# ScalarE's function tables loaded by the program, with logarithm and exponential taken from one set

## The diff under test

The program now loads ScalarE's tables itself. A counter holds the name of the set that was loaded last, and `load_tables` loads another only if the name differs. Four sets are used: one with logarithm and exponential, one with sigmoid and tanh, one with silu and one with gelu. With loads in the program the compiler puts in none. The functions are called with the same operands and the same semaphores as before.

```diff
@@ -321,7 +321,18 @@
     cnt.next("dve_bank")
 
 
+LOG_EXP, SIGMOID_TANH, SILU, GELU = ("natural_log_exp_and_others", "sigmoid_and_others", "silu_and_others",
+                                    "gelu_and_others")
+
+
+def load_tables(act, cnt, name):
+    if cnt["table set"] != name:
+        act.preload_act_table_set(name)
+        cnt["table set"] = name
+
+
 def inverse_root_scalar(act, cnt, sem, k, ap, width, eps):
+    load_tables(act, cnt, LOG_EXP)
 
     first = k.root_banks[cnt.next("root_bank") - 1]
     parts = [ap] if len(ap.shape) == 2 else [ap[:, c, :] for c in range(ap.shape[1])]
...
@@ -391,6 +403,7 @@
 
 
 def cond_stage_scalar(act, cnt, sem, k):
+    load_tables(act, cnt, SILU)
 
     act.wait_ge(sem.act_bank_free, BANKS + cnt["act_bank"])
     act.wait_ge(sem.cond_cleared, 1)
...
@@ -779,14 +794,17 @@
 def hgrn_gates_scalar(act, cnt, sem, k, l, step):
 
     if step < 4:
+        load_tables(act, cnt, SIGMOID_TANH)
         act.activation(k.hk[:, step, :], k.p[:, ZF + step, :], ACT.Sigmoid, scale=-1.0)
     elif step == 4:
+        load_tables(act, cnt, SIGMOID_TANH)
         act.activation(k.lbd[:, :], k.lbdiff[:, :], ACT.Sigmoid).then_inc(sem.act_done, 1)
         act.wait_ge(sem.act_done, cnt.next("act_done"))
         act.activation(k.p[:, ZF:ZF + 4, :], k.p[:, ZF:ZF + 4, :], ACT.Sigmoid).then_inc(sem.gates_ready, 1)
         act.wait_ge(sem.gates_ready, cnt.next("gates_ready given"))
     elif step == 5:
         hgrn_silu_scalar(act, cnt, sem, k, l)
+    load_tables(act, cnt, LOG_EXP)
 
 
 def lower_bound_vector(dve, cnt, sem, k):
...
@@ -1345,6 +1366,8 @@
     for step in range(steps[0], steps[1]):
         c, func = PROJECT_STEPS[step]
         rows = IN_G if c == NG else P
+        if func == ACT.Sigmoid:
+            load_tables(act, cnt, SIGMOID_TANH)
         act.wait_ge(sem.act_bank_filled, cnt.next("act_bank"))
         bank = k.bank["act"][(cnt["act_bank"] - 1) % BANKS]
         act.activation(k.p2[0:rows, c, :], bank[0:rows, 0:SEQ], func).then_inc(sem.act_bank_free, 1)
...
@@ -1809,6 +1834,7 @@
 
 
 def nsa_prepare_scalar(act, cnt, sem, k, l):
+    load_tables(act, cnt, GELU)
     act.wait_ge(sem.blocks_zeroed, cnt.next("blocks_zeroed"))
     for kind in range(2):
         act.wait_ge(sem.act_bank_filled, cnt.next("act_bank"))
...
```

## The program it belongs to

```python
def rms_norm(x, w):            # before every mixer and every feed-forward, and inside the mixers
    y = xf * lax.rsqrt(jnp.mean(xf * xf, axis=-1, keepdims=True) + EPS)
...
def first_block(...):          # per layer
    ...                        # silu(c) @ w_ada; differential attention: softmax
    # gated recurrence: sigmoid of the forget gates, silu of the output gate, head norm
    return (jax.nn.silu(gate) * val) @ w_down          # conv_ffn
...
def rwkv7_mixer(...):
    log_w = -jax.nn.softplus(-(w0 + jnp.tanh(zw) @ w2)) - 0.5
    decay = jnp.exp(-jnp.exp(log_w.astype(f32)))
    a = jax.nn.sigmoid(a0 + za @ a2)
    g = jax.nn.sigmoid(zg) @ g2
    kk = kk * lax.rsqrt(jnp.maximum(jnp.sum(kk * kk, axis=-1, keepdims=True), 1e-12))
...
def nsa_compress(...):
    return jax.nn.gelu(flat @ w1, approximate=False) @ w2
...
def peer_ffn(...):             # per token and head: 16 experts
        gate = jax.nn.softmax(score, axis=-1)
        h = jnp.einsum('thkd,td->thk', u_tab[expert], zb).astype(jnp.float32)
        act = (gate * jax.nn.gelu(h, approximate=False)).astype(zb.dtype)
        return jnp.einsum('thk,thkd->td', act, v_tab[expert])
```

## Where the time went without the edit

| | before |
|---|---|
| median of 3 runs | 4257.3 us (4249.45 to 4267.22) |
| profiled execution: time / span | 4262.26 us / 4260.5 us |
| TensorE matmul busy | 3551.4 us (83%) |
| VectorE busy | 1856.8 us (44%) |
| GpSimd busy | 1203.9 us (28%) |
| ScalarE busy | 891.1 us (21%) |
| mean granted TensorE clock | 0.952 |
| chain of waits, shares | PE 52%, DMA 15%, issue 13%, POOL 11%, DVE 4%, ACT 3% |

### Its profile

The page is one execution under the profiler, slowest core; times in us unless marked ns, Lnnn a source line. Parts: engine busy times, 40 slices in busy tenths (PEclk is TensorE's granted clock), DMA queues, the critical chain, the costliest instruction groups (busy, mean ns, idle before and its releaser), DMA issues.

```text
span 4260.5 us, 38201 instructions
## 1 busy us (share of the span) xinstructions
PE 3551.4 (83%) x14180; PEld 2189.8 (51%) x14180; DVE 1856.8 (44%) x4250; ACT 891.1 (21%) x2038; POOL 1203.9 (28%) x1091
## 2 busy tenths in 40 slices
PE   7989899999978989997987666678997897766667
PEld 3457344444567877885772222226885783222223
DVE  1046223301162413444466666652543546666664
ACT  2053111101141102004322112111201612112112
POOL 0002000000020000000057777772000017777775
PEclk8999899999969999998999999999898999999999
DMA  5248122222203444224379999995224159999997
GB/s 182 72 131 264 45 74 79 94 74 79 72 9 119 136 133 137 69 50 120 109 289 375 357 357 374 358 390 205 71 56 114 50 190 346 366 354 367 371 373 316
DMA packets 424975, 823.15 MB, mean 193 GB/s; under 512 B 25504, under 2 KB 290902, under 8 KB 424535
## 3 DMA queue, kind: packets, MB, share of 16 engines
q0 software_dynamic: 147744, 538.77, 33.6%
q1 hardware_dynamic: 268238, 271.76, 20.4%
q10 hardware_dynamic: 8808, 10.17, 1.0%
HBM read 819.54 MB, written 4.22 MB: 193 GB/s over the span
## 4 chain that ended last, share of the span: by engine, by line
PE 52%; DMA 15%; issue 13%; POOL 11%; DVE 4%; ACT 3%; SPq 1%; ACTq 0%; DVEq 0%; POOLq 0%
PE bank L1183 11%; DMA main<-in_peer_v,ints 9%; PE bank L513 7%; POOL main L2450 6%; PE bank L1263 5%; PE bank L1336 5%; PE bank L2229 5%; DMA scratch<-in_peer_v,ints 5%; POOL scratch L2450 4%; PE bank L1149 2%; PE bank L2086 2%; PE bank L1502 2%; PE bank L2193 2%; PE bank L862 1%; PE bank L2106 1%
## 5 line engine op out<-in xcount | busy, mean ns | idle before, releaser
L2229 PE MATMUL bank<-main,scratch 128*128 128x512 f32 x1196 | 592.8, 621 | 253.7 <-DMA main<-in_peer_v,ints 237.0
L2229 PEld LDWEIGHTS bank<-main,scratch 128*128 128x128 f32 x1196 | 207.9, 192 | 635.6 <-issue 390.9
L2229 PE MATMUL bank<-scratch 128*128 128x512 f32 x788 | 385.5, 613 | 166.7 <-DMA scratch<-in_peer_v,ints 158.7
L2450 POOL DMA_INDIRECT main<-in_peer_u,ints x308 | 343.6, 1116 | 590.0 <-DVE ints L2343 495.7
L2419 DVE CUSTOM_DVE_ANT_0 main<-main 128x1024 f32<-128x1024 f32 x308 | 375.2, 1225 | 286.1 <-DMA main<-in_peer_u,ints 284.4
L1183 PE MATMUL bank<-main,ring 128*128 128x512 f32 (+1 forms) x1408 | 459.4, 490 | 11.2 <-ACT main L497 11.2
L1336 PE MATMUL bank<-xreg,ring 128*128 128x256 f32 (+1 forms) x1760 | 401.8, 387 | 10.4 <-DVE xreg L1304 10.4
L2290 ACT ACTIVATE scratch<-tables,scratch 128x128 f32<-128x128 f32 x496 | 180.7, 396 | 988.2 <-PE bank L2229 671.7
L2450 POOL DMA_INDIRECT main<-in_peer_v,ints x308 | 351.6, 1142 | 93.9 <-issue 54.9
L1183 PEld LDWEIGHTS bank<-main,ring 128*128 128x128 f32 x1408 | 270.2, 192 | 200.4 <-issue 180.1
L1336 PEld LDWEIGHTS bank<-xreg,ring 128*128 128x128 f32 (+1 forms) x1760 | 333.7, 193 | 62.6 <-issue 15.2
(11 more groups left out here) (390 smaller groups left out, 4350.8 us busy)
## 6 DMA issues: line engine op xcount, KB each, us to landing
ring<-in_w_in SPq DMA_DIRECT2D x78, 1024.0 KB, 5.1
ring<-in_w_ada SPq DMA_DIRECT2D x48, 1024.0 KB, 5.4
ring<-in_w_up SPq DMA_DIRECT2D x44, 1024.0 KB, 5.0
ring<-in_w_out SPq DMA_DIRECT2D x16, 1024.0 KB, 5.0
ring<-in_w_down SPq DMA_DIRECT2D x16, 1024.0 KB, 4.9
ring<-in_peer_wq SPq DMA_DIRECT2D x16, 1024.0 KB, 5.2
ring<-in_nsa_ck_w SPq DMA_DIRECT2D x16, 512.0 KB, 5.5
ring<-in_nsa_cv_w SPq DMA_DIRECT2D x16, 512.0 KB, 10.7
```

Source lines behind the costliest of these rows:

```text
L2229: ins = pe.matmul(banks[half], k.diag[:, d % DIAGS, :], k.gather[n % slots][:, half * 512:half * 512 + 512], start=first, stop=last)
L2450: pool.indirect_dma_start(k.gather[n % slots], None, tables[table], bass.IndirectOffsetOnAxis(ap=k.expert[:, t, h * TOPK + i:h * TOPK + i ...
```

## A guess before measuring

The prediction took the norms as the bound, TensorE idle while ScalarE takes a logarithm and an exponential. Savings of 15.4, 2.6 and 2.6 us summed to 20.6 us, from 4257.3 to 4237 us, range 4222 to 4255 us.

## On the chip

Faster: a run takes 0.51% less time than it did.

The changed kernel took 4228.58 us, the median of 15 runs (4209.18 to 4242.95), beside 4253.56 us for the kernel before over 15 runs (4223.5 to 4267.88). The medians are 25.0 us apart and the means 21.5 us. The ratio, which the text goes by from here on, is 0.9949 with an interval of [0.9934, 0.9964]: 21.7 us less, 15 to 28 us.

The account below looks back on a forecast made before the run.

Parts of the forecast that it names:

- Twelve norms in full, 15.4 us: Token norms and two head norms of the first block's recurrence: everything waits for them, so 12 exponential loads save 15.4 us.
- Two of the other six roots, 2.6 us: Other six inverse roots have TensorE projections or DMA of panels beside them; two counted as on the path, 2.6 us.
- Moving it gives nothing: Logarithm's load before the last norm ended at 4221.3 us, ahead of a 24.68 us wait for TensorE; moving it gains nothing.
- The sigmoid's load, 2.6 us: Load at L1425, twice, between the tanh and the products that wait; going ahead of the wait saves 2.6 us.
- The expert stages, nothing: In the two expert stages TensorE waits for gathered rows, not ScalarE, and exponential and gelu still alternate: no gain.

## Afterwards

### Why the prediction was right, and where its sum was not

It forecast 4237 us, a gain of 20.6 us and 0.48%, and the kernel gained 21.7 us and 0.51% (15 to 28 us). The main cause is the one it named, but three terms of the sum were wrong, and that they nearly cancelled is luck.

**The cause.** The load of the exponential's table stood between the logarithm and the exponential of every inverse root, 1.283 us in which TensorE and VectorE had nothing to do at a norm. One set for both functions removed it. With the program placing every load ahead of its wait but the two functions in two sets again, the kernel took 4247.8 us beside 4244.4 us for the kernel before, a ratio of 1.0002 [0.9981, 1.0022]: the gain was gone.

**Twelve norms in full, 15.4 us: it held.** With one load put back in these twelve the kernel took 18 us more than the changed one (8 to 29), and with four loads in each 77 us more (58 to 96), where their time is 61.6 us. There is no sign that anything is absorbed.

**Two of the other six roots, 2.6 us: half of it is shown.** With four loads in each of those six, 30.8 us of loads, the kernel took 12.3 us more than the changed one (1 to 23), so not all are on the path. One surely is: behind the root of the first block's first recurrence, ScalarE empties the banks of the conditioning products, and TensorE's wait for that was 1.6 us before and is 0.3 us now. The root of the second layer's recurrence could not be told from the spread. Of the four in the second block, two held TensorE up for 9.2 us more with the four loads, but its waits for weight panels got 8.8 us shorter; the other two could not be told from the spread.

**"Moving it gives nothing": this step failed.** It was read from one norm, the last, whose logarithm's load was over 24.68 us ahead of its operand. At three other norms of the kernel before (521.57, 1322.43 and 1572.93 us) the load began only after the wait, and a fourth (1597.56 us) stood behind DMA issues. All four are gone from the path, 5.1 us. At one of these norms the time from the end of the wait to the first modulated chunk went from 4.17 to 1.59 us, two loads and not one. The three that waited are what placement alone earns, 3.8 us: with every load placed by the program but two sets, that same time was 2.87 us, and at the other two norms as well no load followed the wait.

**The sigmoid's load, 2.6 us: this step failed too.** It was to go ahead of the wait for the shifted features. It did, in the program; but on the chip that wait had ended before ScalarE came to it, and TensorE's wait for the two functions is 5.0 us in total before and after. A load ahead of a wait is free only where the engine does wait there.

**The sum by what the traces showed** is 15.4 + 5.1 + 1.3 (TensorE's shorter wait behind the recurrence's root) + 0 = 21.8 us, beside 21.7 us measured. The agreement to 0.1 us is chance, as the measured gain has 6 us on either side. The single terms below 6 us rest on waits in one profiled execution of each kernel, and not on times.

**The expert stages, nothing: it held as far as can be told.** They hold 15.4 us of the 31.1 us between the two profiled spans, but a kernel with the changed kernel's instructions there took 14.5 us more in them. The ratio over 15 runs of each kernel, 21.7 us, is what to go by.

### What to carry to other kernels

Look for a table load whose neighbours are two dependent functions on the path: it can't be moved out of the way, only removed, by a set that holds both, and it is worth its 1.28 us each time nothing runs beside it. For every other load, read from the timeline whether the idle time stands on the load (exposed) or on the function behind it (hidden), at every place and not at one, since one helper's load was hidden at some calls and exposed at others. Then ask whether the engine waits at the new place at all, because a load moved ahead of a wait that is already over costs what it did.

### What the runs showed of the hardware

- TensorE's clock can fall behind a wait of a few microseconds, and that costs more time. Four loads in the recurrence's root held TensorE up for 5.45 us, and the same products right behind the wait took 1.02 and 1.94 us instead of 0.61 and 1.07, at a granted clock of 0.50 (1.2 GHz) instead of 1.00 (2.4 GHz). The Trainium skill ("TensorE: Matmul & The Clock Gate", The HAM clock gate) has the array fall to 1.2 GHz when it has been idle and come back with activity. That agrees with the low clock behind this wait.
- It isn't a fixed price. A wait of 1.6 us at the same place was followed by a clock of 0.52 in the kernel with two sets (363.3 to 370.0 us) and of 1.00 in the kernel before (364.3 to 371.0 us). A later stage of 246 to 259 us was 13 us longer or shorter with its granted clock, 0.91 or 0.97, whatever loads it had.
- A delay can also cost nothing: where TensorE waits for weight panels behind it, 9.2 us more of waiting for ScalarE were followed by 8.8 us less of waiting for the panels.
- Putting the loads by hand did not change what one costs: 1283 ns in the groups of every kernel, for whichever set.
- In the program, a row of four loads of the same set left one load in the trace, although that set was active already. To cost a load by repeating it, two sets have to alternate.
